# Loading the compression weights and the first four token tiles during the preparation stage

### What is the reference?

```python
def reference(x, c, w_ada, b_ada, norm1_g, ..., w_in, ..., cmp_k, cmp_v, w_out, w_ff1, w_ff2):
    mod = c @ w_ada + b_ada
    sh1, sc1, ga1, sh2, sc2, ga2 = split(mod, 6)
    h = rms_norm(x, norm1_g) * (1.0 + sc1) + sh1
    x = x + ga1 * hybrid_mixer(h, ...)
    h = rms_norm(x, norm2_g) * (1.0 + sc2) + sh2
    x = x + ga2 * (jnp.square(jax.nn.relu(h @ w_ff1)) @ w_ff2)

def hybrid_mixer(h, w_in, ...):
    proj = h @ w_in                       # u, q, kc, vc, ksl, vsl, kw, vw, g
    k_cmp = rms_norm(compress_blocks(kv4(kc), *cmp_k), kc_gain)
    v_cmp = compress_blocks(kv4(vc), *cmp_v)
    k_sel = rms_norm(kv4(ksl), ks_gain)
    k_win = rms_norm(kv4(kw), kw_gain)
    ...
    pool_out = causal_multiscale_pool(u, w_pool, pool_scale)
    attn_out = nsa_attention(q, k_cmp, v_cmp, k_sel, v_sel, k_win, v_win, gates)
    return concatenate([pool_out, attn_out]) @ w_out

def compress_blocks(kv, pos_emb, w1, b1, w2, b2):   # blocks of 32 tokens, stride 16
    blocks = kv[:, idx] + pos_emb[:, None, :]
    hid = jax.nn.gelu(flat(blocks) @ w1 + b1)       # w1: 2048 x 256, one for keys, one for values
    return hid @ w2 + b2
```

### What does the change do?

The staging of `w_ada` and `w_in` moves to where `KT` will lie, so that all four blocks of `w_ada` have a place of their own and none waits for a product. SyncE then loads the first four token tiles in the preparation, once the product that reads `m.early` is done, and GpSimd issues the loads of `W1c`, `W2c` and `posT` when the fourth block of `w_ada` has landed. TensorE's first product waits for c only, no longer for the other constants. `stage_kv` leaves out what is already issued.

```diff
--- before.py
+++ after.py
@@ -241,6 +241,11 @@
                 m.Wkv = sb("Wkv", [128, 8, 768], BF16, st)
                 m.brow2 = sb("brow2", [33, 512], BF16, st)
                 m.bcol = sb("bcol", [128, 2], F32, st)
+                m.W1c = [sb("W1c%d" % kv, [128, 32, 256], BF16, st) for kv in range(2)]
+                m.W2c = sb("W2c", [128, 2, 2, 64], BF16, st)
+                m.posT = sb("posT", [64, 2, 32], BF16, st)
+                m.d_x = [sem("kv_d_x%d" % j) for j in range(4)]
+                m.d_w1, m.d_w2 = sem("kv_d_w1"), sem("kv_d_w2")
                 with ExitStack() as st2:
                     stage_prep(nc, m, st2, sb, sem)
                 nc.all_engine_barrier()
@@ -262,29 +267,34 @@
     cols, modcol, ones, banks = m.cols, m.modcol, m.ones, m.banks
     modrow = sb("modrow1", [1, 2048], F32, st)
     badar = sb("badar1", [1, 2048], F32, st)
-    wst = [m.early.rearrange("p (k n) -> p k n", k=8)] + [sb("wst%d" % j, [128, 8, 512], F32, st)[:] for j in (1, 2)]
-    wkv = sb("wkv", [128, 8, 768], F32, st)
+    kt0, kt1 = m.KT[0][:].bitcast(F32), m.KT[1][:].bitcast(F32)
+    wst = [m.early, kt0[:, 0:4096], kt0[:, 4096:8192], sb("wst3", [128, 4096], F32, st)[:]]
+    wst = [w.rearrange("p (k n) -> p k n", k=8) for w in wst]
+    wkv = kt1[:, 0:6144].rearrange("p (k n) -> p k n", k=8)
     sh33 = sb("sh33", [128, 8, 33], F32, st)
     brow = sb("brow_kv", [33, 768], F32, st)
     wada_v = m.wada.rearrange("(k p) n -> p k n", p=128)
     d_const, d_wst, d_wkv = sem("pr_d_const"), [sem("pr_d_wst%d" % j) for j in range(4)], sem("pr_d_wkv")
+    d_cond = sem("pr_d_cond")
     g_set, p_mod, v_mod = sem("pr_g_set"), sem("pr_p_mod"), sem("pr_v_mod")
     p_modc, v_modc, v_col, v_sh = sem("pr_p_modc"), sem("pr_v_modc"), sem("pr_v_col"), sem("pr_v_sh")
     p_b, v_b, p_bc = sem("pr_p_b"), sem("pr_v_b"), sem("pr_p_bc")
 
     def sp(e):
-        e.dma_start(out=cols[:, 0:8], in_=m.ccol_d[:, :]).then_inc(d_const, 16)
+        e.dma_start(out=cols[:, 0:8], in_=m.ccol_d[:, :]).then_inc(d_cond, 16)
         for n in range(4):
             if n == 3:
-                e.dma_start(out=wkv[:], in_=m.w_in[:, 1024:1792].rearrange("(k p) n -> p k n", p=128)).then_inc(d_wkv, 16)
-                e.wait_ge(p_mod, 1)
-            e.dma_start(out=wst[n % 3], in_=wada_v[:, :, n * 512:(n + 1) * 512]).then_inc(d_wst[n], 16)
+                e.dma_start(out=wkv, in_=m.w_in[:, 1024:1792].rearrange("(k p) n -> p k n", p=128)).then_inc(d_wkv, 16)
+            e.dma_start(out=wst[n], in_=wada_v[:, :, n * 512:(n + 1) * 512]).then_inc(d_wst[n], 16)
             if n == 0:
                 e.dma_start(out=m.ident[:], in_=m.ident_d[:, :]).then_inc(d_const, 16)
                 e.dma_start(out=cols[:, 8:16], in_=m.g1c_d[:, :]).then_inc(d_const, 16)
                 e.dma_start(out=cols[:, 16:24], in_=m.g2c_d[:, :]).then_inc(d_const, 16)
                 e.dma_start(out=cols[:, 40:56], in_=m.smallc_d[:, :]).then_inc(d_const, 16)
                 e.dma_start(out=badar[:], in_=m.bada[:, 0:2048]).then_inc(d_const, 16)
+        e.wait_ge(p_mod, 1)
+        for s in range(4):
+            e.dma_start(out=m.early[:, s * D:(s + 1) * D], in_=m.xr[s * 128:(s + 1) * 128, :]).then_inc(m.d_x[s], 16)
 
     def pool(e):
         e.memset(ones[:], 1.0).then_inc(g_set, 1)
@@ -292,14 +302,20 @@
         e.memset(m.epsc[:], EPS)
         e.memset(sh33[:], 0.0).then_inc(g_set, 1)
         e.memset(m.brow2[:], 0.0).then_inc(g_set, 1)
+        e.wait_ge(d_wst[3], 16)
+        for kv in range(2):
+            for h in range(2):
+                e.dma_start(out=m.W1c[kv][h * 64:(h + 1) * 64], in_=m.w1_d[kv][:, :, :]).then_inc(m.d_w1, 16)
+        e.dma_start(out=m.W2c[:], in_=m.w2_d[:, :, :, :]).then_inc(m.d_w2, 16)
+        e.dma_start(out=m.posT[:], in_=m.pos_d[:, :, :]).then_inc(m.d_w2, 16)
 
     def pe(e):
-        e.wait_ge(d_const, 96)
+        e.wait_ge(d_cond, 16)
         e.wait_ge(g_set, 1)
         for n in range(4):
             e.wait_ge(d_wst[n], 16)
             for k in range(8):
-                mm = e.matmul(banks[n][0:1, :], lhsT=cols[:, k:k + 1], rhs=wst[n % 3][:, k, :], start=(k == 0), stop=(k == 7))
+                mm = e.matmul(banks[n][0:1, :], lhsT=cols[:, k:k + 1], rhs=wst[n][:, k, :], start=(k == 0), stop=(k == 7))
             mm.then_inc(p_mod, 1)
         e.wait_ge(v_mod, 4)
         for j in range(16):
@@ -319,7 +335,8 @@
         mm.then_inc(p_bc, 1)
 
     def dve(e):
-        e.wait_ge(d_const, 96)
+        e.wait_ge(d_cond, 16)
+        e.wait_ge(d_const, 80)
         e.tensor_copy(out=m.identb[:], in_=m.ident[:])
         e.tensor_scalar(out=cols[:, 56:57], in0=cols[:, 43:44], scalar1=0.125, scalar2=None, op0=ALU.mult)
         for n in range(4):
@@ -371,10 +388,8 @@
     kn = [sb("kn%d" % j, [128, 2, 128], F32, st) for j in range(2)]
     kwst = [sb("kwst%d" % j, [128, 128 + 384 * j], BF16, st) for j in range(2)]
     vwst = [sb("vwst%d" % j, [128, 1 + 3 * j, 2, 66], BF16, st) for j in range(2)]
-    W1c = [sb("W1c%d" % kv, [128, 32, 256], BF16, st) for kv in range(2)]
-    W2c = sb("W2c", [128, 2, 2, 64], BF16, st)
+    W1c, W2c, posT = m.W1c, m.W2c, m.posT
     B2c = sb("B2c", [128, 128], F32, st)
-    posT = sb("posT", [64, 2, 32], BF16, st)
     cT = [[sb("cT%d_%d" % (kv, b), [128, 16, 129], BF16, st) for b in range(2)] for kv in range(2)]
     spill = sb("spill", [128, 2, 16], BF16, st)
     xjunk = sb("xjunk", [128, 1024], BF16, st)
@@ -382,9 +397,9 @@
     ctok = sb("ctok", [128, 2, 2, 64], F32, st)
     ckn = sb("ckn", [128, 2, 64], F32, st)
     cst = sb("cst", [128, 3, 2], F32, st)
-    d_x, d_sv = [sem("kv_d_x%d" % j) for j in range(NX)], [sem("kv_d_sv0"), sem("kv_d_sv1")]
+    d_x, d_sv = m.d_x, [sem("kv_d_sv0"), sem("kv_d_sv1")]
     d_kw, d_vw = [sem("kv_d_kw0"), sem("kv_d_kw1")], [sem("kv_d_vw0"), sem("kv_d_vw1")]
-    d_w1, d_w2, d_ov = sem("kv_d_w1"), sem("kv_d_w2"), sem("kv_d_ov")
+    d_w1, d_w2, d_ov = m.d_w1, m.d_w2, sem("kv_d_ov")
 
     a_xs, a_xr, v_xr, v_xn = sem("kv_a_xs"), sem("kv_a_xr"), sem("kv_v_xr"), sem("kv_v_xn")
     d_t = [sem("kv_d_t%d" % j) for j in range(3)]
@@ -455,7 +470,7 @@
         for s in range(NT + 6):
             if 0 <= s - NX < NT:
                 sp_turn(e, s - NX)
-            if s < NT:
+            if NX <= s < NT:
                 e.dma_start(out=xs[s % NX], in_=m.xr[s * 128:(s + 1) * 128, :]).then_inc(d_x[s % NX], 16)
             if s == 4:
                 e.dma_start(out=B2c[:], in_=m.b2_d[:, :].broadcast_to([128, 128])).then_inc(d_ov, 16)
@@ -757,11 +772,6 @@
 
 
     def pool(e):
-        for kv in range(2):
-            for h in range(2):
-                e.dma_start(out=W1c[kv][h * 64:(h + 1) * 64], in_=m.w1_d[kv][:, :, :]).then_inc(d_w1, 16)
-        e.dma_start(out=W2c[:], in_=m.w2_d[:, :, :, :]).then_inc(d_w2, 16)
-        e.dma_start(out=posT[:], in_=m.pos_d[:, :, :]).then_inc(d_w2, 16)
         e.memset(m.VO7[:], 0.0).then_inc(g_zero, 1)
         e.memset(m.VOn[:], 0.0).then_inc(g_zero, 1)
         e.memset(m.Vsel[:, NT, :, :], 0.0).then_inc(g_zero, 1)
```

### Where does the old version spend its time?

How to read it: one execution, slowest core, us unless ns; L and a number is a source line. 1 busy time by engine, 2 the same in 40 slices (tenths; PEclk the granted TensorE clock), 3 DMA queues, 4 the chain that set the end, 5 groups by cost and what they waited for, 6 DMA issues and landing times. The chain is left out here.

```text
span 2996.1 us, 46361 instructions; the slowest of 8 cores (2975.8 to 2996.1 us)
## 1 busy us (share of the span) xinstructions
PE 2525.6 (84%) x13652; PEld 1123.1 (37%) x13652; DVE 1276.4 (43%) x2820; ACT 1705.6 (57%) x2499; POOL 171.0 (6%) x168
## 2 busy tenths in 40 slices
PE   6398888885695689999999999999887577999998
PEld 1144444442353234344433444444332233333333
DVE  1255555553775322131321332233445345665665
ACT  0355555553121589999999999999885222111111
POOL 0000000001111000000000000000000020121110
PEclk8688888887797799999999999999998789999999
DMA  5998888884593110110101000000010361121202
GB/s 155 195 208 180 189 192 180 188 190 104 175 263 84 15 27 1 27 21 7 25 1 25 23 21 3 21 21 18 18 27 17 76 196 35 43 69 45 57 1 113
DMA packets 284612, 243.72 MB, mean 81 GB/s; under 512 B 208498, under 2 KB 241778, under 8 KB 284051
## 3 DMA queue, kind: packets, MB, share of 16 engines
q1 hardware_dynamic: 266420, 197.60, 27.4%
q0 software_dynamic: 17952, 43.15, 6.2%
HBM read 194.34 MB, written 25.45 MB: 73 GB/s over the span
## 5 line engine op out<-in xcount | busy, mean ns | idle before, releaser
L1678 ACT ACTIVATE PT<-bk 128x1024 bf16<-128x1024 f32 x1168 | 1138.0, 1024 | 152.2 <-PE bk L1546 94.7
L1546 PE MATMUL bk<-MQ,KT 128*128 128x512 bf16 x2176 | 654.1, 381 | 24.9 <-DVE MQ L1771 16.1
L1565 PE MATMUL bk<-PT,Vsel 128*128 128x512 bf16 x2176 | 641.6, 379 | 12.3 <-DVE osb L1714 10.0
L481 PE MATMUL bk<-Wkv,xT 128*128 128x512 bf16 (+1 forms) x1024 | 245.4, 392 | 114.9 <-DVE kn L686 58.4
L1565 PEld LDWEIGHTS bk<-PT,Vsel 128*128 128x128 bf16 x2176 | 207.8, 97 | 283.3 <-issue 43.2
L1981 ACT ACTIVATE rst<-bk 128x512 f32<-128x512 f32 x128 | 76.3, 597 | 410.7 <-PE bk L1930 375.2
L1546 PEld LDWEIGHTS bk<-MQ,KT 128*128 128x128 bf16 x2176 | 163.2, 97 | 260.5 <-issue 210.1
L1945 PE MATMUL bk<-W2b,hid 128*128 128x512 bf16 x1024 | 241.5, 378 | 20.4 <-DVE x L2050 17.2
L1730 DVE TENSOR_SCALAR rsc<-bk 128x1 f32<-128x1 f32 x128 | 19.9, 156 | 547.0 <-PE bk L1588 546.9
L1930 PE MATMUL bk<-hT,W1b 128*128 128x512 bf16 x1024 | 225.2, 379 | 11.3 <-ACT rst L1981 7.5
L2050 DVE TENSOR_TENSOR x<-bk,x 128x512 f32<-128x512 f32 x256 | 176.3, 691 | 79.9 <-PE bk L1945 62.6
(11 more groups left out here) (210 smaller groups left out, 2669.4 us busy)
## 6 DMA issues: line engine op xcount, KB each, us to landing
Woutb<-xr SPq DMA_DIRECT2D x128, 512.0 KB, 4.9
wring<-w_ada POOLq DMA_DIRECT2D x16, 1024.0 KB, 7.5
w2st<-w_ff SPq DMA_DIRECT2D x32, 512.0 KB, 3.2
W1b<-w_ff POOLq DMA_DIRECT2D x8, 1024.0 KB, 9.1
x<-xr SPq DMA_DIRECT2D x16, 512.0 KB, 5.7
out<-x SPq DMA_DIRECT2D x16, 512.0 KB, 2.6
Woutb<-w_ada SPq DMA_DIRECT2D x2, 2048.0 KB, 15.3
wst<-w_ada SPq DMA_DIRECT2D x2, 2048.0 KB, 17.6
```

Of the source, the lines that this page charges most:

```text
L481: e.matmul(o, lhsT=xT[q % 2][:, k, c0:c0 + 128], rhs=m.Wkv[:, k, 256:256 + n], start=(k == 0), stop=False)
L1546: mm = e.matmul(o, lhsT=lk, rhs=MQ[p][g][:, s_ // 16, :], start=True, stop=(mk is None))
L1565: mm = e.matmul(OB[g], lhsT=lv, rhs=PT[n % NPT][:, g * 512:(g + 1) * 512], start=(idx == 0), stop=(idx == nb - 1))
L1678: e.activation(out=PT[n % NPT][:], in_=SC[n % 2][:], func=AF.Exp).then_inc(a_e, 1)
```

### How fast was the old version?

| | us |
|---|---|
| time, median of 3 runs | 3008.5 (3001.15 to 3012.58) |
| profiled execution: its own time | 2997.13 |
| profiled execution: span of the slowest core, core 3 | 2996.1 |
| spans of the other cores | 2975.8 to 2994.6 |
| PE busy | 2525.6 (84%) |
| ACT busy | 1705.6 (57%) |
| DVE busy | 1276.4 (43%) |
| mean granted TensorE clock, by core | 0.921 to 0.925 |

### Faster or slower?

Change in run time: -0.9%.

| | before | changed |
|---|---|---|
| time, median of 19 runs each | 3007.08 us | 2981.95 us |
| ratio, 95% interval | | 0.991 (0.9886 to 0.9933) |
| profiled execution, its own time | 2997.13 us | 2985.1 us |
| its spans by core | 2975.8 to 2996.1 us | 2955.6 to 2984.0 us |
| mean granted clock by core | 0.921 to 0.925 | 0.921 to 0.926 |

The kernel is 0.9% faster, some 27 us by the ratio. In some executions of either kernel one die runs at a lower clock; the ratio leaves these out, the medians do not. The profiled execution was among the slower ones of the changed kernel and, of the kernel before, among the faster ones, so the profiles show less of the gain: the mean span of the eight cores went from 2989.0 to 2972.1 us. "Last product" is the last one that reads `xT`.

A forecast was written before the change was run, and what follows sets the result against it. The prediction took a late start, not a busy engine, to bound the kernel: with weights and token loads moved into the idle DMA hole, the first product comes 28 us sooner, 3008.5 - 28 = 2980.5; predicted 2981 us, between 2969 and 2996.

The forecast's parts named there:

- The start is late because the DMA engines are full with weights: Start of the key stage: compression weights, 27 us of all DMA engines, delay the first product; moved, it starts 28 us sooner.
- The preparation does not get shorter: Preparation: the fourth block of `w_ada`, awaited until 43.15 us, lands no earlier; the barrier stays at about 73.5 us.
- The key stage opens at 73.5 us, and a transpose needs 6.2 us: Key stage opening: ScalarE starts at 73.5 instead of 77.92, transpose issued at about 77.5, landing 6.2 us, first product about 84.
- The stage keeps its pace, so the gain reaches the end: Key stage and after: some 4.6 us a tile as before, nothing later depends on absolute time, so 28 us reach the end.
- A chain through TensorE, ScalarE and VectorE: Key stage: its pace of some 4.6 us a tile is set by a chain through these three engines.
- The clock, named as the strongest risk: After the shorter pause: mean clock 0.01 lower costs 27 us, time stays at 3008; within 0.5% had chance 0.13.

### Why was the prediction right, and where it was only lucky?

**The main cause.** The gain comes from taking one burst of 4.27 MB of compression weights out of the key stage, where it stops the transposes for as long as it runs, and putting it into 33 us in which the DMA engines had nothing to do. With the first token tiles loaded early but the weights put back at the start of the key stage, the first product started at 108.0 us and the kernel was no faster than before (ratio 0.9986, 0.9955 to 1.0018). With the weights early and the tiles back in the key stage, it started at 88.2 and the ratio was 0.9928; with both early at 84.7 and 0.991.

**"The start is late because the DMA engines are full with weights": right.** The first product was to start at 84 us instead of about 111; it started at 84.7 in the mean of the cores (85.08 on core 0). Behind "full" lies something sharper than shared bandwidth. The software queue that brings the weights and the hardware queue that brings the tiles and the transposes took turns packet by packet: 111 packets to 111 in ten microseconds of the kernel before, 147 to 148 in twelve with the tiles early and the weights back, where the hardware queue held the transpose. A packet of weights holds 16 KB, a transpose consists of about 1,000 small packets, so one transpose waits for all the weights. In the kernel before it also stood behind token tiles in its own queue, which the same turns slowed. The Trainium skill, "DMA: Bandwidth & Descriptors", section "Queues, rings and completion order", has this rule of turns between queues by packet, and the counts agree with it.

**"The preparation does not get shorter": right.** The fourth block of `w_ada` was first used at 44.1 us in the mean of the cores, and at 43.4 before, although it now had a place of its own; the DMA engines had been full up to there in both kernels. The last instruction of the preparation started at 74.5 us in the mean, against 73.3 before; the unchanged preparation gave 74.6 in another kernel's profile, so this difference is within what it varies. The slots for the staging only made room for the early loads.

**"The key stage opens at 73.5 us, and a transpose needs 6.2 us": both missed, in opposite directions.** The key stage opened (ScalarE's first instruction) at 77.2 us in the mean, 3.7 late. Some 1.5 us of this is a preparation that ended later than on the core the forecast was read from; the other 2.2 us are a wait behind it. The weights (issued from 44.91 on core 0, the last of their queue landed at about 47.7 + 29.3 = 77.0 us) were still in flight when the other engines of most cores had reached the barrier: core 0 started its last instruction of the preparation at 73.00 and opened the stage at 77.65, while core 6, which started it at 76.02, opened at 76.49. In the two runs that had no weights in flight at the barrier (all of them in the key stage, or only half of them early) every core opened 0.48 us after the start of that last instruction. That the barrier waits for transfers of the software queue is what these times fit; which instruction waits was not looked for. Against that stood the first transpose: on core 0 it was issued at 81.69 and its product started at 85.08, 3.4 us later, and not the 6.2 us taken from the median of the first four transposes before; the DMA engines were almost idle by then. The two errors of some 4 and 3 us cancelled in the sum, and that is luck: the forecast of 84 for the first product is closer than its terms.

**"The stage keeps its pace, so the gain reaches the end": nearly.** The stage took 601.2 us from first to last product, against 596.4 (4.70 and 4.66 us a tile). Of these 4.8 us the first group of four tiles accounts for about one: up to the first product for the compression the gain was 24.7 us (132.0 to 107.3 in the mean of the cores), against 26.0 at the first product. The rest is spread over the stage; its cause was not looked for. 21.2 us were left at its end, and 16.9 in the mean span of the cores. These are one execution of each kernel; the ratio over the runs, 0.991, is 27 us with an interval from 20 to 34, so whether anything was really given back stays open.

**"A chain through TensorE, ScalarE and VectorE" was the right picture of the stage, but not complete.** Two readings were possible: a stage limited by the DMA engines, 86% busy, in which each transfer costs its own time, or a chain that a burst interrupts. Loading the weights once more in 32 pieces over the stage cost 8 us; the same bytes in one burst at tile 64 cost 35 us (20 to 25 on the cores where the burst ran at full rate). Loading the weights in the kernel before only after eight tiles won 24 us at the start of the stage and lost them again as soon as the weights ran (ratio 0.9974, 0.9946 to 1.0002). So the stage has room for the bytes but not for the burst. That it can neither work ahead of a burst nor catch up for want of buffers (three `xn`, four token slots) is argued, not tested. And the pieces came in packets of 1.6 KB in the mean instead of 16 KB, so their gentler effect may be owed to the gaps, to the smaller packets or to both.

**The clock, named as the strongest risk, did not move:** 0.921 to 0.926 by core after, 0.921 to 0.925 before.

### What carries over to other kernels?

In these kernels a long load of large packets on one DMA queue stopped a stage that lives on transfers of many small packets on another, for as long as the load ran and not only for its share of the bandwidth. To see whether that happens, compare the packet counts and sizes of the two queues in that window. Put such a load where the DMA engines are idle, and let it end before the next barrier; where it must run inside the stage, try small pieces with small packets, which cost 8 us here instead of 35. Look for the hole first: here a row of zeros in the DMA digits, 33 us long and just ahead of the stall, showed that the 27 us of weights would fit.

### What did the runs show of the hardware that was not expected?

**Turns by packet.** The counts of the two queues were equal, or nearly, where the hardware queue had packets waiting: 111 and 111, 240 and 238, 147 and 148, and 260 and 254 in the burst on core 0 (400 to 420 us). They were not from 84 to 104 us with the weights back in the key stage and the tiles early (243 and 165): the transpose issued at 84.73 moved its first small packet only at 90.2. What it waited for in those 5.5 us stays open.

**A crawl.** On some cores the transfers did not just take turns, they slowed to a quarter. Core 4 in the run with the burst, 410 to 430 us (columns as above), and the landing times of its loads, which were 13.2 and 24.4 us on core 0:

```profile
410.00:420.00 10.00, 0.00 (x0) 0.00 (x0) 0.00 (x0) 0.00 (x0) 0.00 (x0) 0.50 1.29 66
420.00:430.00 10.00, 0.00 (x0) 0.00 (x0) 0.00 (x0) 0.00 (x0) 0.00 (x0) 0.50 1.37 56
```

```profile
KT<-cmp_w_k POOLq DMA_DIRECT2D x2, 1024.0 KB, 39.2
KT<-cmp_w_v POOLq DMA_DIRECT2D x2, 1024.0 KB, 67.0
```

The engines count as busy (1.29 and 1.37) and move 56 to 66 GB/s, against 185 to 218 on core 0 in the burst. It was seen on four cores of that run (1, 4, 5 and 6, with 13 to 83 GB/s in one slice of 10 us or more), on two of the run with half of the weights late (cores 4 and 7), and in the kernel before with the weights after eight tiles on core 7 (53 GB/s) and, for a shorter time, on core 3 (92); never where the weights ran alone in the preparation, and not in the two kernels that load them at the start of the key stage, beside one or two transposes. It was seen only where the load met a running stage; what sets it off stays open.

**The clock in the preparation.** The last instruction of the preparation started between 72.6 and 78.1 us on the cores of the changed kernel. From 44 to 54 us core 2, the latest, was granted 0.66 of full speed in the mean and core 3 0.83, both between the half and the full clock, after both had stood idle for some 9 us in front of the fourth block; the products on that block took 9.65 and 8.62 us. Why one core gets its clock back later than the other the trace does not tell.
